# Down projection of a decoder block by seven block products in float16

### What does this kernel compute?

```python
merged = sigmoid(g_ret) * (o_ret @ w_ret_up) + sigmoid(g_moba) * (o_moba @ w_moba_up)
x = x + merged @ w_out                              # [2048, 2048]
h2 = rmsnorm(x, ffn_norm_w)
up = causal_dwconv(h2 @ w_ffn_up, conv_w, conv_b)   # [2048, 2 * 5632]
a, b = jnp.split(up, 2, axis=-1)
x = x + (jax.nn.silu(a) * b) @ w_ffn_down           # [2048, 5632] @ [5632, 2048]
return rmsnorm(x, final_norm_w)                     # mean over the 2048 channels of a row
```

### Which lines change?

The output is now made in four stages `st`, each one half of the contraction (22 chunks) by one half of the columns (1024). A stage has eight units `m` of two row tiles; a unit is a 2x2 by 2x2 block product, with blocks of 128 rows, 11 chunks and 512 columns, made with seven block products of 11 matmuls each in place of eight. The very first unit stays plain. All operands are float16. VectorE forms four sums of activation blocks for each unit (one in place) and four sums of weight blocks for each stage; three PSUM results of a unit are copied out by ScalarE and added by VectorE.

A row's norm needs both column halves: stage 2 stores its weighted, not yet scaled half to `scr_x4`; stage 3 loads it again (`e_xp`), scales it, and stores both. Each stage reads the activations of its contraction half, so these are read four times in place of two. Activation tiles are two deep (two rows each), `e_xr` three deep, weights two stages deep. The DRAM to DRAM conversions move from the merge to the up projection, and two transposing loads of the retention stage move by four steps.

```diff
+D_PRODUCTS = {"d_p1": ("y", (0, 0), 0), "d_p2": ("x", (0, 1), 2), "d_p3": ("z", "s4", 3), "d_p4": ("y", (1, 1), "t4"),
+              "d_p5": ("z", "s1", 1), "d_p6": ("y", "s2", "t2"), "d_p7": ("y", (1, 0), "t3")}
...
+def pe_d_unit(pe, k, m):
+
+    st = m // 8
+    pe.wait_ge(*k.act_out.at("d_k1", m))
+    pe.wait_ge(*k.dve_out.at("d_t2", st))
+    pe.wait_ge(*k.dve_out.at("d_sum2", m))
+    pe_d_product(pe, k, m, "d_p6")
+    pe.wait_ge(*k.dve_out.at(*(("f_c12", NU - 1) if m == 1 else ("d_c22" if m == 2 else "d_c12", m - 2))))
+    pe.wait_ge(*k.dve_out.at("d_t1", st))
+    pe_d_product(pe, k, m, "d_p5")
+    pe.wait_ge(*k.act_out.at("d_k2", m))
+    pe.wait_ge(*k.dve_out.at("d_t3", st))
+    pe.wait_ge(*k.dve_out.at("d_sum3", m))
+    pe_d_product(pe, k, m, "d_p7")
+    if m + 1 < ND:
+        pe_d_first(pe, k, m + 1)
+    pe.wait_ge(*k.act_out.at("d_k3", m))
+    pe.wait_ge(*k.dve_out.at("d_t4", st))
+    pe_d_product(pe, k, m, "d_p4")
+    if m + 1 < ND:
+        pe_d_second(pe, k, m + 1)
+    pe.wait_ge(*k.dve_out.at("d_c22", m))
+    pe.wait_ge(*k.dve_out.at("d_sum4", m))
+    wait_weight(pe, k, st, 3)
+    pe_d_product(pe, k, m, "d_p3")
...
+def act_ffn_down(act, k):
...
+    for m in range(1, ND):
+        act.wait_ge(*k.psum_full.at("d_p6", m))
+        if m >= 2:
+            act.wait_ge(*k.dve_out.at("d_sum", m - 1))
+        act_d_keep(act, k, m, 2)
+        if m - 1 >= 16:
+            act_d_squares(act, k, m - 1)
+        act.wait_ge(*k.psum_full.at("d_p7", m))
...
+        act_d_keep(act, k, m, 3)
+        if m + 1 < ND:
...
+            act_d_keep(act, k, m + 1, 1)
+        if m - 1 >= 24:
+            act_d_scale(act, k, m - 1)
...
 def dve_ffn_down(dve, k):
...
+    for m in range(1, ND):
+        if m >= 2:
+            dve_d_add(dve, k, m - 1, 0, 1)
+        if m - 1 >= 24:
+            dve_d_norm(dve, k, m - 1)
+        if m + 1 < ND:
+            for which in (1, 2, 3, 4):
+                dve_d_sum(dve, k, m + 1, which)
...
+        if 16 <= m - 1 < 24:
+            dve_d_weigh(dve, k, m - 1)
+        elif m - 1 >= 24:
+            dve_d_out(dve, k, m - 1)
+        dve_d_add(dve, k, m, 1, 1)
+        if m % 8 == 7 and m + 1 < ND:
+            dve_d_weights(dve, k, m // 8 + 1, 3)
+            dve_d_weights(dve, k, m // 8 + 1, 2)
+            dve_d_weights(dve, k, m // 8 + 1, 1)
+        dve_d_add(dve, k, m, 1, 0)
+        if m % 8 == 7 and m + 1 < ND:
+            dve_d_weights(dve, k, m // 8 + 1, 4)
+        if m + 1 < ND:
+            dve_d_add(dve, k, m + 1, 0, 0)
...
 def sp_ffn_down(sp, k):
...
+    for m in range(ND):
+        if m + 2 < ND:
+            if m == 0:
+                sp.wait_ge(*k.psum_full.at("d_plain", 1, 1))
+            else:
+                sp.wait_ge(*k.psum_full.at("d_p2", m))
+                sp.wait_ge(*k.dve_out.at("d_sum4", m))
+            sp_dg(sp, k, m + 2, 0)
+        if m >= 1 and 3 <= m + 2 < ND:
+            sp.wait_ge(*k.xr_out[(m - 1) % 3].at(m - 1))
+            load_xr(sp, k, m + 2)
...
+        if m + 2 < ND:
+            if m >= 1:
+                sp.wait_ge(*k.psum_full.at("d_p4", m))
+            sp_dg(sp, k, m + 2, 1)
+        if m < 16:
+            sp.wait_ge(*k.dve_out.at("d_sum", m))
+            dst = pair_rows(k.x3, m)
+        elif m < 24:
+            sp.wait_ge(*k.dve_out.at("e_y", m))
+            dst = k.x4[m % 8 * 256:(m % 8 + 1) * 256, :].rearrange("(r p) c -> p r c", p=128)
         else:
...
+            sp.wait_ge(*k.dve_out.at("e_y", m))
+            dst = pair_rows(d["out"], m)
+        sp.dma_start(out=dst, in_=T[f"e_xr{m % 3}"][:]).then_inc(*k.xr_out[m % 3].mark(m))
+        if m >= 24:
+            sp.wait_ge(*k.act_out.at("e_xp", m))
+            sp.dma_start(out=pair_rows(d["out"], m % 8), in_=T[f"e_xp{m % 2}"][:]).then_inc(*k.xp_out[m % 2].mark(m))
+            if m + 2 < ND:
+                sp.wait_ge(*k.xp_out[m % 2].at(m))
+                load_xp(sp, k, m + 2)
...
@@ def pool_program(pool, k):
-        if w != "up" and (7 <= n <= 12 or n >= 20) and turned < len(TURNED):
-            pool_turned(pool, k, TURNED[turned])
-            turned += 1
...
     for v in range(3, len(VISITS)):
         pool_fring(pool, k, v)
+        if 5 <= v < 5 + len(TURNED):
+            pool_turned(pool, k, TURNED[v - 5])
...
@@ def sp_ret(sp, k):
-        if h == 3 and n in (5, 7):
+        if h == 3 and n in (5, 11):
```

More of the change, by code:

```diff
@@ L29 @@
 HC = KC // 2
+QC = NH // 2
+ND = 4 * 8
 NTAIL = 5
@@ L921, in pe_ffn_up @@
     k.psum_full.also("end", "ffn_up")
[L924 to L940, removed]
@@ L943 @@
[L943 to L956, removed]
-def pe_ffn_down(pe, k):
[L960 to L978, removed]
@@ new lines, in d_weight, with wait_weight, pe_d_plain @@
+def d_weight(k, st, what):
+    return k.tile[f"d_{what}" if isinstance(what, str) else f"d_w{4 * (st % 2) + what}"]
+def wait_weight(eng, k, st, i):
+    eng.wait_ge(*(k.wd16_in[i].at("all") if st == 0 else k.wd_in[4 * (st % 2) + i].at(st)))
+def pe_d_plain(pe, k):
+    for row in range(2):
+        pe.wait_ge(*k.dg_in[row].at(0))
+        for col in range(2):
+            if row == 1:
+                pe.wait_ge(*(k.act_out.at("f_c21", NU - 2) if col == 0 else k.dve_out.at("f_c12", NU - 2)))
+            for half in range(2):
+                if row == 0:
+                    wait_weight(pe, k, 0, 2 * half + col)
+                act, wt = d_block(k, 0, (row, half)), d_weight(k, 0, 2 * half + col)
+                for kc in range(QC):
+                    mm = pe.matmul(k.ps[D_PLAIN[row, col]][:, :], act[:, kc * 128:(kc + 1) * 128], wt[:, kc, :],
+                                   start=(half == 0 and kc == 0), stop=(half == 1 and kc == QC - 1))
+            mm.then_inc(*k.psum_full.mark("d_plain", row, col))
@@ new lines, in pe_d_product, with pe_d_first @@
+def pe_d_product(pe, k, m, what):
+    kind, acts, weights = D_PRODUCTS[what]
+    act, wt = d_block(k, m, acts), d_weight(k, m // 8, weights)
+    for kc in range(QC):
+        mm = pe.matmul(k.ps[f_bank(kind, NU + m)][:, :], act[:, kc * 128:(kc + 1) * 128], wt[:, kc, :],
+                       start=(kc == 0 and what in D_OPENS), stop=(kc == QC - 1), skip_group_check=True)
+    mm.then_inc(*k.psum_full.mark(what, m))
+def pe_d_first(pe, k, m):
+    wait_weight(pe, k, m // 8, 0)
+    pe.wait_ge(*k.dg_in[2 * (m % 2)].at(m))
+    pe.wait_ge(*(k.act_out.at("f_c21", NU - 1) if m == 1 else k.dve_out.at("d_c21", m - 2)))
+    pe_d_product(pe, k, m, "d_p1")
@@ new lines, in act_d_scale @@
+def act_d_scale(act, k, m):
+    T = k.tile
+    u = m % 8
+    act.wait_ge(*k.xp_in[m % 2].at(m))
+    act.wait_ge(*k.dve_out.at("e_rstd", m))
+    for r in range(2):
+        x = T[f"e_xp{m % 2}"][:, r, :]
+        a = act.activation(out=x, in_=x, func=AF.Copy, scale=T["e_rstd"][:, 2 * u + r:2 * u + r + 1])
+    a.then_inc(*k.act_out.mark("e_xp", m))
+def act_ffn_down(act, k):
+    act.wait_ge(*k.psum_full.at("end", "ffn_up"))
+    act.wait_ge(*k.dve_out.at("end", "ffn_up"))
+    act.wait_ge(*k.psum_full.at("d_p1", 1))
+    act_d_keep(act, k, 1, 1)
+    for m in range(1, ND):
[7 more added lines that the diff above has]
+        if m >= 2:
+            act.wait_ge(*k.dve_out.at("d_e22", m - 1))
+        act_d_keep(act, k, m, 3)
+        if m + 1 < ND:
+            act.wait_ge(*k.psum_full.at("d_p1", m + 1))
+            act.wait_ge(*k.dve_out.at("d_e11", m))
+            act_d_keep(act, k, m + 1, 1)
+        if m - 1 >= 24:
+            act_d_scale(act, k, m - 1)
+    act_d_squares(act, k, ND - 1)
+    act_d_scale(act, k, ND - 1)
@@ L1851, in dve_ffn_up, with xr_part @@
     k.dve_out.also("end", "ffn_up")
-def dve_ffn_down(dve, k):
[L1856 to L1868, removed]
+def xr_part(k, m, row, col):
+    return k.tile[f"e_xr{m % 3}"][:, row, col * 512:col * 512 + 512]
@@ new lines, in dve_d_sum @@
+def dve_d_sum(dve, k, m, which):
+    out, x, y, op = {1: ("s1", (1, 0), (1, 1), ALU.add), 2: ("s2", "s1", (0, 0), ALU.subtract),
+                     3: ((1, 0), (0, 0), (1, 0), ALU.subtract), 4: ("s4", (0, 1), "s2", ALU.subtract)}[which]
+    if which == 1:
+        for row in range(2):
+            dve.wait_ge(*k.dg_in[2 * (m % 2) + row].at(m))
+        if m >= 3:
+            dve.wait_ge(*k.psum_full.at("d_p3", m - 2))
+    else:
+        dve.wait_ge(*k.dve_out.at("d_sum2" if which == 4 else "d_sum1", m))
+    dve.tensor_tensor(out=d_block(k, m, out), in0=d_block(k, m, x), in1=d_block(k, m, y), op=op).then_inc(
+        *k.dve_out.mark(f"d_sum{which}", m))
@@ new lines, in dve_d_weights @@
+def dve_d_weights(dve, k, st, which):
+    out, x, y, op = {3: ("t3", 3, 1, ALU.subtract), 2: ("t2", "t3", 0, ALU.add), 1: (1, 1, 0, ALU.subtract),
+                     4: ("t4", 2, "t2", ALU.subtract)}[which]
+    if which == 3:
+        for i in range(4):
+            wait_weight(dve, k, st, i)
+    elif which == 1:
+        dve.wait_ge(*k.dve_out.at("d_t3", st))
+        if st == 0:
+            dve.wait_ge(*k.psum_full.at("d_plain", 1, 1))
+    else:
```

(105 more changed lines are left out.)

158 lines of the change are left out of this document (97 added, 61 removed).

### Where does the old version spend its time?

The page is one execution under the profiler, slowest core; times in us unless marked ns, Lnnn a source line. Parts: engine busy times, 40 slices in busy tenths (PEclk is TensorE's granted clock), DMA queues, the critical chain, the costliest instruction groups (busy, mean ns, idle before and its releaser), DMA issues.

```text
span 3682.2 us, 54795 instructions; the slowest of 8 cores (3656.5 to 3682.2 us)
## 1 busy us (share of the span) xinstructions
PE 3525.6 (96%) x17744; PEld 1658.4 (45%) x17744; DVE 1945.1 (53%) x3763; ACT 1217.0 (33%) x2115; POOL 192.7 (5%) x366
## 2 busy tenths in 40 slices
PE   6999989999988999899999999999999999999998
PEld 3445444444443444344444444444444444444444
DVE  3357757465464444344235777777777783111322
ACT  5345645222341221111223444444444441000111
POOL 0000000000000101110000000000000000110000
PEclk9999999999998999899999999999999999999999
DMA  8467776232168969964852333333433366867441
GB/s 235 101 105 136 119 141 124 46 64 54 31 115 123 148 107 153 135 125 94 227 181 90 59 66 69 69 66 60 91 67 69 66 174 143 251 170 190 173 156 78
DMA packets 424401, 429.91 MB, mean 117 GB/s; under 512 B 346016, under 2 KB 360992, under 8 KB 408864
## 3 DMA queue, kind: packets, MB, share of 16 engines
q0 software_dynamic: 50624, 169.37, 28.0%
q1 hardware_dynamic: 373504, 257.03, 27.0%
HBM read 446.78 MB, written 104.86 MB: 150 GB/s over the span
## 4 chain that ended last, share of the span: by engine, by line
PE 85%; DMA 9%; DVE 3%; issue 2%; SPq 1%; ACT 0%; DVEq 0%; POOL 0%; ACTq 0%; POOLq 0%
PE ps L853 28%; PE ps L976 16%; PE ps L383 12%; PE ps L701 8%; PE ps L391 8%; PE ps L804 5%; DMA scr_mg<-g_mg 3%; PE ps L724 2%; PE ps L728 2%; DVE m_s L1448 1%; PE ps L551 1%; DMA m_pt<-m_p 1%; PE ps L518 1%; DMA e_xr<-scr_x 1%; DMA o_mgt<-scr_mg 1%
## 5 line engine op out<-in xcount | busy, mean ns | idle before, releaser
L976 PE MATMUL ps<-d_wd,d_gtt 128*128 128x512 bf16 x2816 | 610.4, 380 | 6.3 <-DVE e_xr L1863 6.3
L383 PE MATMUL ps<-hT,wt 128*128 128x512 f16 x2176 | 498.3, 382 | 3.4 <-DVE r_rt L1345 2.6
L976 PEld LDWEIGHTS ps<-d_wd,d_gtt 128*128 128x128 bf16 x2816 | 276.0, 98 | 340.5 <-issue 9.8
L391 PE MATMUL ps<-wv,hT 128*128 128x512 f16 x1536 | 356.6, 384 | 12.3 <-DMA wv<-w_big 11.3
L853 PE MATMUL ps<-h,fring 128*128 128x512 f16 x1376 | 325.0, 379 | 1.5 <-ACT f_ua L1257 1.5
L853 PE MATMUL ps<-h,f_t 128*128 128x512 f16 x1376 | 325.0, 379 | 1.0 <-ACT f_u L1232 1.0
L1863 DVE TENSOR_TENSOR e_xr<-ps,e_xr 128x512 f32<-128x512 f32 x128 | 87.9, 690 | 443.5 <-PE ps L976 401.5
L383 PEld LDWEIGHTS ps<-hT,wt 128*128 128x128 f16 x2176 | 210.5, 98 | 237.5 <-issue 9.1
L853 PE MATMUL ps<-h_s,f_t 128*128 128x512 f16 x1376 | 311.0, 379 | 0.5 <-DVE h L1723 0.5
L1232 ACT ACTIVATE f_u<-ps 128x512 f32<-128x512 f32 x172 | 102.9, 598 | 404.9 <-PE ps L853 403.2
L804 PE MATMUL ps<-o_wout,o_mgt 128*128 128x512 bf16 x1024 | 225.7, 381 | 5.6 <-DMA o_mgt<-scr_mg 5.6
(11 more groups left out here) (179 smaller groups left out, 4227.7 us busy)
## 6 DMA issues: line engine op xcount, KB each, us to landing
wt<-w_cols POOLq DMA_DIRECT2D x88, 512.0 KB, 8.3
fring<-w_upt POOLq DMA_DIRECT2D x88, 512.0 KB, 6.9
e_xr<-scr_x SPq DMA_DIRECT2D x32, 1024.0 KB, 7.4
scr_gt<-f_g SPq DMA_DIRECT2D x88, 256.0 KB, 2.6
d_gtt<-scr_gt SPq DMA_DIRECT2D x32, 704.0 KB, 8.5
g_u<-w_cols POOLq DMA_DIRECT2D x40, 512.0 KB, 10.1
p_xt<-x SPq DMA_DIRECT2D x16, 1024.0 KB, 13.6
o_xb<-x SPq DMA_DIRECT2D x16, 1024.0 KB, 6.1
```

Of the source, the lines that this page charges most:

```text
L383: mm = pe.matmul(k.ps[bank][:, :], wt[:, kc, :], k.tile[f"hT{j // 2}"][:, kc, j % 2 * 512:j % 2 * 512 + 512], start=(kc == 0), stop=(kc == ...
L391: mm = pe.matmul(k.ps[bank][:, :], k.tile[f"hT{t // 8}"][:, kc, t % 8 * 128:t % 8 * 128 + 128], k.tile["wv"][:, kc, :], start=(kc == 0), s ...
L976: mm = pe.matmul(k.ps[DOWN_BANKS[n % 8]][:, :], gt[:, kc * 128:(kc + 1) * 128], T[f"d_wd{w}"][:, kc, :], start=(kc == 0), stop=(kc == NH - 1))
```

### How long did it take before?

| what | value |
|---|---|
| median of 2 timed runs | 4159.94 us (4012.07 to 4307.8) |
| the profiled execution's own time | 3683.25 us |
| its span on the slowest core | 3682.2 us |
| TensorE matmul busy | 3525.6 us (96%) |
| VectorE busy | 1945.1 us (53%) |
| ScalarE busy | 1217.0 us (33%) |
| DMA, whole span | 429.91 MB, mean 117 GB/s |
| from 3000 to 3300 us of the span | TensorE 292.73 us, VectorE 87.89 us, DMA share 0.75, 203 GB/s |
| from 3300 to 3640 us | TensorE 340.00 us, VectorE 82.81 us, DMA share 0.52, 157 GB/s |
| chain of waits, share of the down projection's matmul line (L976) | 16% |

### Did it help?

The kernel now needs 2.3% more time.

The change made the kernel slower. On the same chips the changed kernel took 3815.97 us median of 11 executions and the kernel before 3707.43 us median of 10; the ratio is 1.0234, with a 95% interval of 1.0167 to 1.0302: clearly slower, though whether by more than 2% the interval leaves open. Executions in which the cores of one die ran disturbed are left out of every ratio here, and both runs behind the 4159.94 us of the table before (4012.07 and 4307.8 us) were such; that is why 3707.43 us is the time to compare with. 2.34% of that are 87 us.

The account below looks back on a forecast made before the run. The prediction took TensorE to bound the down projection before; its terms, -73.9 + 10 + 15 + 45 + 10 - 6.3, came to about 0, so it forecast 4160 us, 8 times in 10 between 3650 and 4290.

Parts of the forecast that it names:

- the size of the loops: Down projection: one loop turn takes 18 to 19.5 us from unit 16, 23 to 25 from unit 24, against 16.7.
- a change of weights: Down projection: ScalarE's second copy waits behind four weight sums at each of three changes, 10 us together.
- 341 matmuls fewer, 73.9 us: Down projection: 2475 products in place of 2816 remove 73.9 us of TensorE time.
- VectorE's work hides: Down projection: sums, evictions and additions need 8.3 us of VectorE in a unit's 16.7 us of TensorE, so they hide.
- The loop over store, load, sums and weighing: Down projection: activations load only after an earlier unit's store; 15 us over eight units from 16, 45 over six from 24.
- The start, 10 us: Start of the down projection: weights, activations and residual share the queues, 10 us, less a 6.3 us wait that goes.
- The conversions, nothing: Ahead of the down projection: the conversions move to a stage with idle queues, at no gain or cost.

### Why was the prediction wrong?

The prediction was no change (4160 us on the earlier time, the sum about 0); measured was 2.3% slower. **The main cause: the activation loads come late, most of all from unit 16 on, where SyncE's program, VectorE's sums and the stores form a loop longer than a unit, and the loop, not TensorE, sets the time.** Units 16 to 31 took 112 us more than their matmuls need at the pace of before (173.9 + 204.9 us, less twice 133.6), where the change saves 73.9 us of matmuls in all. With the same transfers in another order on SyncE, the activation loads ahead of the waits for the stores, the ratio went from 1.0234 to 0.9982 and the down projection from 697.3 to 617.8 us (614.2 before the change); with the activation loads after the second unit left out they were 0.9796 and 558.7 us.

**The step that failed is the size of the loops:** the sum had 15 us for units 16 to 23 and 45 for units 24 to 31, and the stretches lost 40 and 71 us on a median core. The first sixteen units lost another 50 us, where the sum had 10 for the start and some for a change of weights. Against it stand 29.6 us that the sum did not have either: the down projection starts that much earlier.

Step by step:

- **341 matmuls fewer, 73.9 us.** Held. Without the reloads (the activation loads after the second unit) the down projection was 55.5 us shorter than that of before, with 16.4 us of waits and 6.2 us of lower clock left in it.
- **VectorE's work hides.** Held: a sum of 1408 elements took 0.89 us (0.9 was put), one of weights 3.09 us (3.1), and without the reloads the three changes of weights cost TensorE 12.8 us of waits on core 7 (10 was put). VectorE's evictions did hold TensorE up in the changed kernel, for 32.8 to 77.2 us a core, but not by their amount: without the reloads no wait for them was left. They stood behind sums that waited for activations.
- **The loop over store, load, sums and weighing.** The mechanism was right, the sizes too small. In units 16 to 23 one turn took 21.4 us on a median core (18.8 to 22.4 on the eight) and not 18 to 19.5. On core 7 the loads took 9.7 us (7 to 8.5 was put), the store 5.96 (5, for which the prediction names no row), the weighing 2.28 (2.4). In units 24 to 29 a turn took 27.9 us (26.4 to 28.8) and not 23 to 25; the store took 9.5 of them and the loads 9.9 on core 7. That this loop makes the waits is shown from two sides: moving the loads ahead of the stores, and moving the weighing ahead of the sums (ratio 1.0064), each shortened those waits and left the matmuls as they were: on a median core units 16 to 31 took 312 and 325 us in place of 379. The Trainium skill, DMA: Bandwidth & Descriptors, section "Anatomy of one DMA — SWDGE (gpsimd) path", says that the DMA engines do not wait on semaphores, the issuing sequencer does before it dispatches. The trace of SyncE's transfers agrees: on core 7 one store of units 16 to 23 landed at 3417.20 us, SyncE issued the load behind that wait at 3417.27 and the activation load at 3417.73, and the DMA share was 0.64 in the two slow stages, 0.92 and 0.87 in the faster ones.
- **The start, 10 us.** The first eight units lost 30 us and the next eight 20, of which 20.6 and 14.6 us were waits. Nothing was put for the second eight but a change of weights. Without the reloads the waits left are 2.7 and 4.1 us, the 4.1 at the change of weights, so the rest comes with the loads. Here the next weights share the DMA engines; whether it is that volume or the order was not separated.
- **The waits cost their own length.** This has no term in the sum: a wait slows the matmuls after it. The granted clock of the down projection was 0.85 to 0.91 on the eight cores, where before it was 0.99 or 1.00, and the matmuls took 49.3 us more than at the pace of before. It is the waits that do it and not the float16 work: without the reloads the same products ran at 0.98, and the kernel before, held for 114.5 us in 24 waits, lost 60.9 us more at a clock of 0.89. Length matters: on core 7, eleven matmuls took 4.85 us after a wait of 6.14 us but the usual 2.53 after one of 1.68. Cores 2 and 3 had long stretches at 0.81 besides, but cores 4 to 7, which had none, lost 44.3 to 51.6 us. How much of this made the kernel longer is another question. Some 40 of the 49.3 us fall in units 16 to 31, and there slow matmuls mostly take up time that TensorE would have waited: on core 7 the chain of waits from 3330 to 3480 us has no link on TensorE, and from 3540 to 3650 us 11%, against 54% from 3160 to 3313 us. So the clock's own share of the loss is nearer to the 10 us of the first sixteen units than to 49.3; no run separates it. The Trainium skill, TensorE: Matmul & The Clock Gate, section "What's actually happening", has the lower of the two clocks, 1.2 GHz, as the default that activity lifts to 2.4 GHz; both runs agree, with 0.98 where TensorE was kept busy and 0.89 where it was held.
- **The conversions, nothing.** Wrong, and to the good. With only the moves ahead of the down projection (the conversions, a transposing load, the first up-projection weights) the ratio was 0.9935 and the down projection started 32.8 us earlier on a median core. On core 7 three waits in the merge, 28.8 us together, shrank to 0.4, and one of 15.7 us came. Which of the moves gave this was not separated, and in the changed kernel four of the eight cores still waited 15.5 to 44.6 us at that place. The prediction looked at what the conversions would meet in the up projection and not at what they cost where they were.

Counted by what TensorE did, the sum is -73.9 + 105.9 (waits, less those of before) + 49.3 - 29.6 (earlier start) = 51.7 us on a median core; the median span went from 3668.3 to 3725.3 us, 57.0. Most of the rest is the tail behind the last matmul's start, 14.8 us on a median core and 10.4 before. The slowest core, which is the metric, went up by more, from 3682.2 to 3775.9 us: core 2 waited 44.2 us at the start of the merge and so began the down projection at 3048.9 us, and its products took 608.42 us where core 7's took 562.12.

### What carries over to other kernels?

Before a change that puts more transfers on one in-order queue, follow one buffer round: who waits for the store, what stands behind that wait in the issuing program, and which engine's program holds the next store back. If the ring is longer than a unit of matmuls, TensorE waits in unit after unit, though the DMA share was only 0.64 here. Issue the loads that TensorE needs ahead of any wait for a store; here that alone took 79.5 us off the down projection.

And price a wait at more than its length where TensorE sets the time: in the kernel before, held for 114.5 us in waits of 4.8 us in the mean, a microsecond of waits cost 1.5, as the clock came down with it. Inside a loop that is longer than TensorE's work the lower clock mostly takes the place of waiting; there the length of the loop is the price. A shorter list of matmuls is worth its full time only where they stay back to back.

### What did the runs show of the hardware?

In the changed kernel the granted clock of cores 2 and 3 stood at 0.81 over long stretches, some 350 to 360 us of the down projection, also where TensorE was busy without a gap; cores 0 and 1 had some 100 us of it, cores 4 to 7 none. Core 2 of the changed kernel, two stretches of the down projection (busy times, clock, DMA share, GB/s):

```profile
3160.00:3200.00 40.00, 40.00 (x154) 16.53 (x152) 15.85 (x23) 3.58 (x6) 0.00 (x0) 0.81 0.64 174
3200.00:3240.00 40.00, 40.00 (x154) 16.57 (x153) 20.69 (x20) 2.99 (x5) 6.36 (x12) 0.81 0.99 205
```

154 matmuls in 40 us are 0.260 us each. That is neither of the two levels, 1.2 and 2.4 GHz, nor waits between them. The Trainium skill, TensorE: Matmul & The Clock Gate, section "Seeing it yourself", has a peak-current limiter that takes a whole die, four cores, to 13/16 of the clock once three of its cores run dense matmuls. 0.81 is that number, but the measurement differs from the page: cores 0 and 1 of the same die had other values in the same stretches (0.96 and 0.91 on core 1), and in the kernel before all eight cores ran their matmuls at 0.99 or 1.00. With the loads ahead of the stores it was cores 0 and 1 that had stretches near 0.81; in the kernel before, with the conversions alone, with the held TensorE and without the reloads no core had any in the down projection. With the weighing ahead of the sums cores 2 and 3 had some. Where it comes from was not tested. The change is slower without it too: cores 4 to 7, without it, have a median span of 3725.3 us where it was 3666.3 before. In the changed kernel core 2's unit products took 46 us longer than core 7's (608.42 against 562.12), but core 2 waited 85.3 us and core 7 117.8: together 693.7 and 679.9 us. On core 3 it was 601.1 and 77.6, together 678.7. The two cores with the low clock waited less for their loads, which fits a loop that sets the time whatever TensorE's clock. With the loads ahead of the stores, cores 0 and 1, which then had the low clock, took 166 to 170 us for units 16 to 23 and for 24 to 31 each, with 8.2 to 12.4 us of waits, where the other six took 147 to 154 and 157 to 170: with the loop shorter, the low clock costs time.
